# Depthwise convolution: five channel tiles on VectorE and three on TensorE, in place of six and two

**Profiler page.** The page is one execution under the profiler, slowest core; times in us unless marked ns, Lnnn a source line. Parts: engine busy times, 40 slices in busy tenths (PEclk is TensorE's granted clock), DMA queues, the critical chain, the costliest instruction groups (busy, mean ns, idle before and its releaser), DMA issues. The chain is left out here.

```text
span 3963.1 us, 50345 instructions
## 1 busy us (share of the span) xinstructions
PE 3292.9 (83%) x18605; PEld 3000.0 (76%) x18605; DVE 2884.7 (73%) x6360; ACT 1427.0 (36%) x2185; POOL 1127.5 (28%) x760
## 2 busy tenths in 40 slices
PE   6868893354999999999978879525489999999999
PEld 5768783254999999999977668425489999999998
DVE  4425479995777777777756956899677777777776
ACT  3534220475333333333323132137633333333332
POOL 2110320000444444444432122000034444444442
PEclk9978797668999999999999989767799999999999
DMA  3110310147988899888851051005599889988886
GB/s 112 50 40 4 107 59 6 33 95 180 325 309 308 310 308 310 309 309 308 310 178 60 32 65 51 15 6 122 140 323 311 309 308 311 309 308 310 308 309 206
DMA packets 427044, 770.14 MB, mean 194 GB/s; under 512 B 230880, under 2 KB 264224, under 8 KB 426400
## 3 DMA queue, kind: packets, MB, share of 16 engines
q1 hardware_dynamic: 321008, 416.47, 34.0%
q0 software_dynamic: 94560, 344.45, 24.3%
q10 hardware_dynamic: 11232, 6.01, 1.2%
HBM read 710.64 MB, written 57.20 MB: 194 GB/s over the span
## 5 line engine op out<-in xcount | busy, mean ns | idle before, releaser
L1818 POOL DMA_INDIRECT rows<-in_utab,gidx x320 | 434.9, 1359 | 1377.9 <-ACT stage L1025 729.3
L1493 DVE TENSOR_TENSOR ring_lo<-raw,ring_hi 128x1024 fp32r<-128x1024 f32 x512 | 625.0, 1222 | 164.7 <-ACT ring_hi L941 164.7
L796 PE MATMUL bank<-hh,ring_hi 128*128 128x384 f32 x2048 | 690.6, 337 | 63.9 <-DVE ring_lo L1493 63.9
L796 PE MATMUL bank<-hh,ring_lo 128*128 128x384 f32 x2048 | 691.3, 338 | 0.0
L941 ACT ACTIVATE ring_hi<-raw 128x1024 fp32r<-128x1024 f32 x598 | 628.6, 1054 | 168.1 <-DMA raw<-in_stream 94.1
L796 PE MATMUL bank<-hl,ring_hi 128*128 128x384 f32 x2048 | 686.9, 335 | 0.0
L1818 POOL DMA_INDIRECT rows<-in_vtab,gidx x320 | 460.5, 1439 | 601.7 <-DVE acc L1525 539.1
L1046 ACT ACTIVATE ga<-bank 128x384 f32<-128x384 f32 x256 | 125.9, 492 | 1368.3 <-PE bank L796 1368.3
L808 PE MATMUL bank<-ring_lo,wh 128*128 128x512 f32 x1536 | 479.0, 393 | 0.0
L808 PE MATMUL bank<-ring_hi,wh 128*128 128x512 f32 x1536 | 477.6, 392 | 0.0
L808 PE MATMUL bank<-ring_hi,wl 128*128 128x512 f32 x1536 | 473.2, 389 | 0.0
(11 more groups left out here) (306 smaller groups left out, 4897.2 us busy)
## 6 DMA issues: line engine op xcount, KB each, us to landing
raw<-in_stream SPq DMA_DIRECT2D x342, 512.0 KB, 4.6
raw<-in_vtab SPq DMA_DIRECT2D x256, 512.0 KB, 5.2
gate_matrix<-stage SPq DMA_DIRECT2D x24, 2048.0 KB, 19.4
gt<-gate_matrix SPq DMA_DIRECT2D x256, 192.0 KB, 4.6
rows<-in_utab,gidx POOLq DMA_INDIRECT x320, 6.7
rows<-in_vtab,gidx POOLq DMA_INDIRECT x320, 6.3
xt<-in_xT SPq DMA_DIRECT2D x1, 2176.0 KB, 16.4
out_yT<-xt ACTq DMA_DIRECT2D x1, 2176.0 KB
```

The lines of the kernel that those rows point to most:

```text
L796: m = T.matmul(PB[1][:, e % 2, 0:ND], w[:, t % SLOTS, k * P:(k + 1) * P], h[:, k, 0:ND], start=(k == 0 and i == 0), stop=(k == KC - 1 and ...
L1493: V.tensor_tensor(ring_lo[:, t % SLOTS, :], raw[raw_buffer(t)][:], ring_hi[:, t % SLOTS, :].bitcast(F32), ALU.subtract).then_inc(s_lo, 1)
L1818: nc.gpsimd.indirect_dma_start(out=rows[:, g % ROW_SLOTS, :], out_offset=None, in_=vtab if is_v else utab, in_offset=bass.IndirectOffsetOn ...
```

**Old kernel.**

- median of 3 runs: 3964.79 us (3963.21 to 3966.12)
- the profiled execution: 3964.93 us
- its span: 3963.1 us
- busy share of the span: TensorE 83%, VectorE 73%, ScalarE 36%, GpSimd 28%
- 2160 to 2200 us, busy: TensorE 28.38, VectorE 40.00 us
- 2240 to 2280 us, busy: TensorE 40.00, VectorE 40.00 us, granted clock 1.00
- 2280 to 2320 us, busy: TensorE 26.82, VectorE 34.57 us, granted clock 0.87

**Reference program.**

```python
def conv_mixer(h, buf, conv_w_pw1, conv_b_pw1, conv_w_dw, conv_b_dw, conv_ln_g, conv_ln_b, conv_w_pw2):
    a = h @ conv_w_pw1 + conv_b_pw1
    u = a[..., :D_MODEL] * jax.nn.sigmoid(a[..., D_MODEL:])
    ...
    up = jnp.concatenate([buf.astype(u.dtype), u], axis=1)
    c = lax.conv_general_dilated(up, conv_w_dw[:, None, :].astype(up.dtype), (1,), 'VALID',
                                 dimension_numbers=('NWC', 'WIO', 'NWC'),
                                 feature_group_count=D_MODEL) + conv_b_dw
    cf = c.astype(jnp.float32)
    mu = jnp.mean(cf, axis=-1, keepdims=True)
    var = jnp.mean(jnp.square(cf - mu), axis=-1, keepdims=True)
    ln = (cf - mu) * lax.rsqrt(var + NORM_EPS) * conv_ln_g.astype(jnp.float32) + conv_ln_b.astype(jnp.float32)
    y = jax.nn.silu(ln).astype(h.dtype) @ conv_w_pw2
    return y, up[:, -(CONV_W - 1):]
```

**Modification.** The third group of VectorE goes, and its tile 4 joins the second; tile 5 goes to TensorE. A third bank for its sums is taken from `PA`, the one that the last `glu` reads; tile 7 uses it, whose matmuls wait for that `glu` anyway.

```diff
@@ -41,7 +41,7 @@
-CONV_DVE, CONV_PE = ((0, 1), (2, 3), (4, 5)), (6, 7)
+CONV_DVE, CONV_PE = ((0, 1), (2, 3, 4)), (5, 6, 7)
 NDIAG = 33
@@ -290,7 +290,7 @@
         psum = [ctx.enter_context(nc.psum_tensor(f"bank{i}", [P, 2, 512], F32)) for i in range(4)]
         PA, PB = psum[0:2], psum[2:4]
-        PCV = PB
+        PCV = [PB[0], PB[1], PA[0]]
```

**Predicted.** The prediction took the engine ending the convolution last, TensorE after the change, as the bound. Taps (33.6 us), later start (5.0), channel sums and store issues put the squares 33.8 us later; 3964.8 + 33, rounded down, gave 3997 us, between 3986 and 4003.

**Effect.** The kernel now needs 0.93% more time.

| | kernel before | changed kernel |
|---|---|---|
| median | 3965.45 us (4 runs, 3963.21 to 3966.99) | 4004.87 us (4 runs, 4000.29 to 4008.51) |
| span of the profiled execution | 3963.1 us | 4006.7 us (its time is 4008.51, the longest of the four) |

The ratio is 1.0093, with a 95% interval of 1.008 to 1.0106: the change costs 39.4 us at the median. The profiled executions differ by 43.6 us. The stage starts alike in both: the last piece of VectorE's first `glu` (a gated unit from here on, numbered from one to eight) starts at 2112.18 us before and at 2112.08 after, so their stamps can be compared directly.

A forecast was written before the change was run, and what follows sets the result against it.

The forecast's parts named there:

- Which engine ends last: Convolution stage: VectorE, the later by 15 us before, would end near 2285 us, and TensorE's taps near 2333.8.
- The price of the taps: TensorE's convolution: 31 more taps at 1.08 us each, at full clock, add 33.6 us.
- The sums behind the last tile: Channel sums: all 32 matmuls follow the last tile, about 8 us after 1.0 us, ending 26.5 us later.
- TensorE's later start: Before TensorE's taps: the seventh gated unit stands behind six steps of three tiles in place of two, 5.0 us later.
- ScalarE's issues: Behind the last tile: state stores issue until 17.7 us after the taps, so squares start 33.8 us later; otherwise 3991 us.
- Rounding down for the clock: End of the sum: 3964.8 + 33 us was rounded down a little for clock and overlap, to 3997.
- The rival in which VectorE's lighter load gains time: Convolution stage: VectorE's taps are the whole path, TensorE's run in slack; 15 us won, 3950 us; chance of faster 0.02.

**Why the prediction was right in kind and short in size.**

**The main cause is the third channel tile on TensorE.** After the change TensorE's taps run alone for 52 us while VectorE, done at 2289.2 us, idles for 61.28 us, and everything behind the convolution needs both (the channel sums that give the mean and the variance, the squares, the second projection). With TensorE's taps cut from 93 to 63, and nothing else changed, the kernel took 3971.1 us, 4.7 us above the kernel before in place of 39.4. With the two side effects taken away (VectorE's tiles in two pairs and a single, the state stores issued earlier) and all 93 taps kept, it still took 3989.8 us, 23.3 us above. The taps cost 33.5 us in the trace, of which TensorE had 12.2 us to spare before.

- **Which engine ends last: right.** I forecast that VectorE's end would fall from 2310.7 to 2285 us, with its 26 us worth nothing, and that TensorE would end the stage. VectorE ended at 2289.2.
- **The price of the taps: right.** 33.6 us forecast for 31 taps at 1.08 us, 33.5 measured, at a granted clock of 1.00 from the first tap to the last (2241.0 to 2341.5 us).
- **The sums behind the last tile: right.** I forecast that all 32 matmuls would come after the taps, 1.0 us and some 8 us. They began 1.1 us after the copy's start and took 7.57 us.
- **TensorE's later start: mis-sized, the step that missed.** TensorE's last two projections and then its taps wait for the seventh of VectorE's eight gated units (the products of sums and sigmoids), which now stands behind a group of three tiles in place of two. I took six tap steps of one more tile, 6 x 0.83 = 5.0 us, as the whole delay. It was 13.0 us in the profiled execution. Two further traces have the same group of three (one with the stores issued earlier, one with fewer taps on TensorE); counted from the first gated unit it was 10.7 us there. The sum of taps was near the mark: 4.8 us, between two traces with an equal number of GpSimd's subtractions in the interval. I had put the rest at nothing, as I had priced VectorE's taps from a stretch in which GpSimd was idle. GpSimd subtracts two tiles of weights at a time, for their low parts, and each such pair stops VectorE for 4.3 us; up to the seventh unit six pairs stood in full in place of five. VectorE also waited 1.0 and 2.4 us for ScalarE's sigmoids, where it waited for none before, and the two projections behind the unit took 0.9 us longer. With the 5.0 us of taps that makes 13.6, against 13.0 measured.
- **How much of those 8 us the change causes is open.** VectorE's and TensorE's work up to the sixth unit is the same in both kernels, and yet the traces differ there: TensorE's granted clock was 0.66 for 5 us from 2128.1 us after the change and 1.00 before it, and the third unit then waited the 1.0 us. With VectorE's tiles in two pairs and a single, the first tap came 9.1 us earlier than after the change and the kernel took 3996.5 us in place of 4004.9, but six pairs stood there too; with the same groups and the stores issued earlier it was five, and the start was back where it had been before the change, to 0.1 us.
- **ScalarE's issues: right, at 6.4 us for a forecast 7.3.** The nine stores are issued one behind the other until 16.6 us after the taps end, and the squares stand behind them. With the stores moved into the wait ahead of the last copy the kernel took 3996.8 us, 9.1 us less of a loss; the squares then started 10.25 us after that copy in place of 16.64.
- **Rounding down for the clock: the wrong way.** I took something off the sum for clock and overlap. But behind the longer pause after the channel sums the variance matmuls were slower: 10.51 us against 7.60, 2.9 us more. The rows by stretch (length, TensorE's busy time, granted clock, share of the DMA engines, GB/s) of the changed kernel show it:

```profile
2342.90:2350.40 7.50, 7.50 (x32) 1.00 1.57 67
2350.50:2359.10 8.60, 0.00 (x0) 0.75 1.64 44
2359.10:2369.60 10.50, 10.49 (x32) 0.72 0.67 19
```

TensorE idled for 8.6 us and the clock fell, to a mean of 0.72 over the matmuls that followed, between its two levels of 1.2 and 2.4 GHz. With both side effects taken away (3989.8 us) the pause was 2.3 us, and the same stretches read:

```profile
2333.10:2340.60 7.50, 7.50 (x32) 1.00 0.00 0
2340.60:2342.90 2.30, 0.07 (x1) 1.00 0.00 0
2342.90:2350.50 7.60, 7.57 (x32) 1.00 0.00 0
```

In sum I forecast 33 us: 33.6 + 5.0 - 12.1 + 7.3, less 0.8. The profiled execution shows 33.5 + 13.0 - 12.2 + 6.4 + 2.9 = 43.6, and the medians 39.4. The 8 us of the start carry most of the difference; the measured 4004.87 us lie 1.9 us above the upper end of my range, 4003. The rival in which VectorE's lighter load gains time is excluded: even the best of the kernels with all 93 taps, at 3989.8 us, is slower than the kernel before.

That the loss is 4.2 us less by the medians than by the profiled executions is not explained by a run. The four executions lie near 4001 (4000.29, 4002.20) and near 4008 (4007.54, 4008.51), as far apart as one or two of GpSimd's pairs, and the traces with a group of three do show either one or two of them between the sixth and the seventh unit. But the first taps of those traces, counted from the first unit, are only 2.4 us apart, and no trace was taken of an execution near 4001, so this is argued only.

**What to carry to other kernels.**

Before work moves from the later of two engines to the earlier, compare the slack between their ends with the whole of what is moved: here some 15 us, of which 12.2 were there to be had at the channel sums, stood against 33.5, and an engine that is ahead can only take what it has to spare. Price a tap, or any repeated step, from the stretch where it will run, with the same neighbours busy, and look for what the longer stretch hides behind it: a release in the middle of a loop comes later with every tile that is added to the loop, and everything that was issued in the shadow of a wait (stores, copies) comes out when the shadow moves.

**What the runs showed of the hardware.**

**GpSimd stops VectorE.** In the changed kernel GpSimd began a pair of subtractions at 2195.78 us. Timelines of GpSimd and of VectorE:

```profile
2195.78 5.19 POOL L1799 TENSOR_TENSOR ring_lo<-raw,ring_hi 128x1024 fp32r<-128x1024 f32 x2 [14.78 <-ACT ring_hi L941]
2210.05 5.43 POOL L1799 TENSOR_TENSOR ring_lo<-raw,ring_hi 128x1024 fp32r<-128x1024 f32 x2 [9.08 <-ACT ring_hi L941]
```

```profile
2195.81 2.90 DVE L1770 SCALAR_TENSOR_TENSOR cv<-up,par,cv 128x512 f32<-128x512 f32 x1
2198.64 2.38 DVE L1770 SCALAR_TENSOR_TENSOR cv<-us,par,cv 128x32 f32<-128x32 f32 x1
...
2210.22 2.37 DVE L1770 SCALAR_TENSOR_TENSOR cv<-us,par,cv 128x32 f32<-128x32 f32 x1
2213.18 2.35 DVE L1770 SCALAR_TENSOR_TENSOR cv<-us,par,cv 128x32 f32<-128x32 f32 x1
```

A tap over 32 tokens takes 2.35 to 2.38 us in place of 0.24, about as long as one subtraction (2.39 and 2.40 us for two that stand singly in the kernel before). With the subtractions cut to 32 columns no tap over 32 tokens took more than 0.29 us between 2120 and 2180 us: it is stopped, and not slowed in proportion (a tap over 512 tokens went from 0.74 to 2.90 us). In the Trainium skill, the page "SBUF — State Buffer", section "Who interferes with whom", says that a VectorE instruction with two inputs in SBUF contends with a GpSimd instruction that reads SBUF, and calls the contention an exclusive lock. The trace agrees. It also shows how such stops act on time: a pair is worth 4.3 us on VectorE, but on the path only where a release that TensorE waits for stands behind it.

**A row of equal stores is not issued at an equal pace.** The nine stores of new state are alike in size, 120 KB in rows of 120 bytes. In the changed kernel the first kept ScalarE's queue for 0.39 us, the second for 0.65, and the other seven for 15.48 us, 2.2 each, all of them in program order ahead of the next activation:

```profile
2341.76 0.39 ACTq L1264 DMA_DIRECT2D out_cb_p<-up  x1
2342.19 0.65 ACTq L1266 DMA_DIRECT2D out_cb_s<-us  x1
```

So the size of the pieces alone does not set the time of an issue. Seven such stores in 15.48 us are 56 GB/s; from 2345 us to the last issue the core's DMA engines were busy for 90% or more and moved 34 to 59 GB/s. That the later issues wait for the transfers ahead of them fits this, but wasn't tried.

**The same short pause did not always give the same clock.** With 2.2 to 2.3 us between the channel sums and the variance matmuls, these took 7.60 us in the kernel with VectorE's tiles in pairs and the stores issued earlier (granted clock 1.00) and 9.29 us in the one with the stores issued earlier alone (0.82). After 8.1 us they took 9.38 us with the fewer taps, and after 8.7 us 10.51 in the changed kernel. What else decides it wasn't tried.
